# Two tiles on one load of the branch B and gate slabs, layer 1 route weights cast DRAM to DRAM, the second tile's x loaded once

## The chip, the cores and the metric

The kernel runs on all 8 cores of one Trainium2 chip. Each core works through two sequences of 4096 tokens of its own; nothing is exchanged between cores. The metric is device time in microseconds of the slowest core.

## The reference, cut to what matters

`x` is 16 x 4096 x 1024 in f32. An input LayerNorm is followed by two layers of this form:

```
h = x @ W_in + b_in          # columns: q | k | v | gate_A | u_B | v_B | gate_B | route_A | route_B
y_a = sliding_window_attention(q, k, v, sinks) * silu(gate_A)      # window 128, 8 query heads, 2 kv heads
y_b = gelu(u) * (tril(W_s) @ LN(gelu(v_B)) + b_s) * silu(gate_B)   # chunks of 128 positions
m   = sigmoid(route_A) * (y_a @ P_A) + sigmoid(route_B) * (y_b @ P_B)
x   = LN(alpha * x + m @ W_out + b_out)
```

W_in has 4864 columns, y_a and y_b are 512 wide, everything else 1024.

## The kernel before

**Tiles and stages.** A tile is 512 tokens; a core has 16. A stage is one layer on one tile, and the 32 stages go in groups of four: tile 0 layer 0, tile 1 layer 0, tile 0 layer 1, tile 1 layer 1, then tiles 2 and 3 in the same way. The residual of the two tiles in work is kept in `xres[:, 0..1]` (f32). `xbf` is the normalised tile in bf16, token by token; `transposes` turns it on TensorE into `xT` (feature by feature) and ScalarE empties the bank with gain and bias. All projections read `xT`.

**Order in a stage.** For each stage s: `region_out(s - 1)` (the output projection of the stage before, 64 matmuls of 512 columns), `region_mid(s)` (the slabs VB for v_B, U for u_B, GB for gate_B, GA for gate_A, with the spatial gating between), `region_attn(s)` (the four route slabs RA, RA+1, RB, RB+1, with the attention in between), `region_pb(s)` (y_b @ P_B, and the transposes of the next stage's x), `region_q(s + 1)`, `region_pa(s)`, `region_kv(s + 1)`. Ahead of stage 0 stand the LayerNorm and transposes of tile 0, `region_q(0)` and `region_kv(0)`.

**Hooks.** Small pieces of work are hung on points of this order: `("u", 2)` is behind the third column block of U, `("r", i)` behind the i-th of 16 route blocks. `resid_hooks` brings x of a tile into `xres` (again, from DRAM), normalises it there and applies gain and bias (`ln_gb`: two multiplies and two adds a quarter, on GpSimd for two quarters). `third_hooks` does `ln_gb` for the stage before last during `region_out`, all four quarters on GpSimd, and stores `y` after layer 1. `lnin_parts` loads x of the next layer 0 tile into the small buffer `stg`, two quarters at a time, for the bf16 copy. `load_scratch`, `sgu_mask`, `sgu_consts` prepare the spatial weights of a layer in `tRa` (layer 0) or `tRb` (layer 1); `load_bout` and `resid_bias` fold b_out into a bias row through the attention's `PT` buffer.

**Weights.** A slab is 128 x 4096 (512 KB for KV, half of that width). They lie in DRAM as f32 (`wpk`) and go through `ring`, four slots in the order `slab_seq`: `release()` frees the oldest and issues the load four places on. The first uses of a slab are loaded from `wpk` by GpSimd's DMA queue, which casts to bf16; in the use that `STORE_AT` names, SP stores the bf16 slab to `ws` in DRAM once it has landed; every later use is a plain bf16 load from `ws` by SP. SP, GpSimd and the others take their instructions in program order, so a store that waits on SP holds what is behind it. Before, layer 0's Q to GA are loaded as f32 twice (stored at the second), the rest of layer 0 once; layer 1's Q to GB twice, GA to RB+1 three times, the rest once.

**Waits.** The program tracks readers and writers by key and puts the semaphore waits in itself; the matmuls, activations and tensor operations are recorded through helpers, so in the rows most carry the helper's line (L247 matmul, L255 activation, L258 tensor-tensor, L268 scalar-tensor-tensor, L278 DMA, L459 and L791 transposes).

## Time and profile before

| what | us |
|---|---|
| median of 3 runs | 3795.09 |
| lowest, highest | 3656.33, 3887.52 |
| the profiled execution, its own time | 3662.12 |
| its span on the slowest core (core 0) | 3660.3 |
| spans of the other cores | 3622.6 to 3653.7 |
| TensorE busy, core 0 | 3432.9 (94%) |
| VectorE, ScalarE, GpSimd busy | 2397.0, 1827.6, 1259.2 |

The span runs from the first to the last instruction of a core in one profiled execution. "Granted clock" is the share of full speed that TensorE's clock had. A row of the timeline is a run of like instructions: start in us, length in us, engine, line, operation, output<-inputs, count, and in brackets the idle time ahead of it with what ended it.

### The profile page before, as it was taken

The numbers are of one execution on the slowest core, as the hardware profiler recorded it, in microseconds if no ns is written. First come the engines' busy times: TensorE is split into PE (matmuls) and PEld (weight loads), VectorE is DVE, ScalarE is ACT, GpSimd is POOL, SyncE is SP. The second block draws the span as 40 slices with busy tenths as digits, with TensorE's granted clock in tenths as the row PEclk, the third lists the DMA queues.
The fourth block names the chain that finished last, engine by engine and source line by source line (L and its number), as shares of the span: only waits on it lengthen the run. The fifth ranks groups of instructions, "written<-read, shape, count | busy, mean of one in ns | idle before, by whom it ended". The sixth has DMA issues, their size and how long they took to land.

```text
span 3660.3 us, 61621 instructions; the slowest of 8 cores (3622.6 to 3660.3 us)
## 1 busy us (share of the span) xinstructions
PE 3432.9 (94%) x18320; PEld 1604.3 (44%) x18320; DVE 2397.0 (65%) x5120; ACT 1827.6 (50%) x4068; POOL 1259.2 (34%) x1169
## 2 busy tenths in 40 slices
PE   5788889999999999999999999999999999999997
PEld 2333434444444444444444444444444444444443
DVE  3545656666666666766667666667666667666666
ACT  3444454554554545554454554454555554565543
POOL 1214223442333432433333323343233443242443
PEclk9899999999999999999999999999999999999998
DMA  8995975437455344444454444544445434444342
GB/s 172 187 223 102 192 174 196 164 114 213 146 188 184 133 156 148 168 174 150 146 182 148 162 143 172 177 162 151 149 140 196 171 141 148 152 174 177 133 148 89
DMA packets 99111, 589.82 MB, mean 161 GB/s; under 512 B 11234, under 2 KB 11490, under 8 KB 42212
## 3 DMA queue, kind: packets, MB, share of 16 engines
q1 hardware_dynamic: 91156, 536.39, 41.6%
q0 software_dynamic: 7056, 49.29, 8.9%
q8 instruction: 158, 2.59, 0.3%
q14 instruction: 165, 1.35, 0.1%
q10 hardware_dynamic: 576, 0.20, 0.0%
HBM read 573.25 MB, written 61.87 MB: 174 GB/s over the span
## 4 chain that ended last, share of the span: by engine, by line
PE 77%; DVE 6%; DMA 6%; ACT 4%; issue 4%; POOL 2%; SPq 0%; DVEq 0%; POOLq 0%; ACTq 0%
PE ps L247 74%; DMA ring<-wpk 3%; DVE xres L258 3%; ACT Pq L765 2%; POOL Pq L258 2%; PE ps L459 2%; PE ps L791 2%; DVE tRa L268 1%; ACT tRa L255 1%; ACT xT L255 1%; DMA stg<-x 1%; POOL xres L258 1%; DMA tRb<-bs 1%; DMA xres<-x 1%; DMA PT<-bout 0%
## 5 line engine op out<-in xcount | busy, mean ns | idle before, releaser
L247 PE MATMUL ps<-xT,ring 128*128 128x512 bf16 x8448 | 1957.5, 382 | 40.7 <-DMA ring<-wpk 29.0
L247 PEld LDWEIGHTS ps<-xT,ring 128*128 128x128 bf16 x8448 | 819.9, 98 | 1013.8 <-issue 98.1
L258 POOL TENSOR_TENSOR xres<-xres,gb 128x512 f32<-128x512 f32 x636 | 834.0, 1315 | 69.5 <-POOL xres L258 1.1
L258 POOL TENSOR_TENSOR Pq<-Pq,rcp 128x512 bf16<-128x512 bf16 x256 | 261.4, 1042 | 1393.0 <-DVE rcp L778 1393.0
L765 ACT ACTIVATE Pq<-ps,nmx 128x128 bf16<-128x128 f32 x1024 | 370.7, 374 | 320.7 <-DVE nmx L268 313.3
L247 PE MATMUL ps<-ring,tRb 128*128 128x512 bf16 x2048 | 455.6, 384 | 48.2 <-DVE tRb L258 38.6
L247 PEld LDWEIGHTS ps<-ring,tRb 128*128 128x128 bf16 x2048 | 199.7, 99 | 294.1 <-issue 64.9
L247 PE MATMUL ps<-ring,xT 128*128 128x512 bf16 (+1 forms) x2048 | 304.3, 299 | 0.0
L255 ACT ACTIVATE xres<-xres,sm_p 128x1024 f32<-128x1024 f32 (+1 forms) x132 | 157.8, 1209 | 282.1 <-DVE sm_p L268 278.8
L247 PE MATMUL ps<-gaT,ring 128*128 128x512 bf16 x1024 | 236.5, 383 | 30.2 <-DVE tRa L268 27.7
L268 DVE SCALAR_TENSOR_TENSOR xres<-xres,ps 128x512 f32<-128x512 f32 x256 | 175.1, 684 | 130.4 <-PE ps L247 124.1
L758 DVE TENSOR_REDUCE nmx<-ps 128x2 f32<-128x256 f32 x512 | 217.7, 425 | 54.6 <-DVE ps L755 2.3
L247 PE MATMUL ps<-gbT,ring 128*128 128x512 bf16 x1024 | 252.0, 379 | 0.0
L258 POOL TENSOR_TENSOR sm_p<-sm_p,neghalf 128x2 f32<-128x2 f32 (+1 forms) x66 | 45.8, 693 | 571.6 <-DVE sm_p L262 562.4
L255 ACT ACTIVATE xbf<-xres,sm_p 128x1024 bf16<-128x1024 f32 x64 | 79.1, 1236 | 294.4 <-DVE sm_p L268 294.4
L268 DVE SCALAR_TENSOR_TENSOR tRb<-tRb,ps 128x512 bf16<-128x512 bf16 x256 | 173.8, 684 | 73.9 <-PE ps L247 34.3
L755 DVE COPY_PREDICATED ps<-upper,ps 128x256 f32<-128x256 uint16 x496 | 208.7, 421 | 20.5 <-PE ps L247 20.4
L765 ACT ACTIVATION_READ_ACCUMULATOR Pq<-ps,nmx 128x1 f32 x1024 | 216.4, 211 | 0.0
L247 PEld LDWEIGHTS ps<-ring,xT 128*128 128x128 bf16 x2048 | 160.1, 98 | 128.2
L268 DVE SCALAR_TENSOR_TENSOR tRa<-tRa,ps 128x512 bf16<-128x512 bf16 x256 | 174.1, 680 | 58.8 <-PE ps L247 58.7
L255 ACT ACTIVATE xT<-ps,cs 128x512 bf16<-128x512 bf16 x256 | 184.7, 773 | 52.2 <-PE ps L459 51.0
L247 PE MATMUL ps<-kpad,qT 128*128 128x512 bf16 x512 | 195.4, 382 | 11.8 <-ACT Pq L765 9.9
(91 smaller groups left out, 3626.9 us busy)
## 6 DMA issues: line engine op xcount, KB each, us to landing
ring<-ws SPq DMA_DIRECT2D x371, 1024.0 KB, 5.9
ring<-wpk POOLq DMA_DIRECT2D x45, 1024.0 KB, 15.5
xres<-x SPq DMA_DIRECT2D x64, 512.0 KB, 7.8
stg<-x SPq DMA_DIRECT2D x60, 512.0 KB, 6.3
y<-xres SPq DMA_DIRECT2D x60, 512.0 KB, 5.5
ws<-ring SPq DMA_DIRECT2D x26, 1024.0 KB, 12.8
ring<-ws SPq DMA_DIRECT2D x28, 512.0 KB, 4.6
gb<-gbr SPq DMA_DIRECT2D x6, 512.0 KB, 16.0
```

What stands on the lines that cost most here:

```text
L247: P.add("pe", lambda e: e.matmul(out, lhsT, rhs, start=start, stop=stop), reads, writes)
L255: P.add("act", lambda e: e.activation(out=out, in_=in_, func=func, **kw), reads, writes)
L258: P.add(eng, lambda e: e.tensor_tensor(out=out, in0=in0, in1=in1, op=op), reads, writes)
L268: P.add("dve", lambda e: e.scalar_tensor_tensor(out=out, in0=in0, scalar=s, in1=in1, op0=op0, op1=op1), reads, writes)
L459: P.add("pe", (lambda o, i: lambda e: e.transpose(out=o, in_=i, identity=ident_bf[:]))(o, i), (("xbf", j), ("ident",)), (("ps", BX),))
L755: P.add("dve", lambda e: e.copy_predicated(out=o[:, :, 1, :], mask=upper[:].bitcast(mybir.dt.uint16).rearrange("p (h k) -> p h k", h=2), d ...
L758: P.add("dve", lambda e: e.tensor_reduce(out=nmx[:, q, 2 * c:2 * c + 2], in_=o[:, :, 1, :], axis=mybir.AxisListType.X, op=ALU.max, negate= ...
L765: P.add("act", (lambda hk: lambda e: e.activation(out=Pq[:, q, hk * 4 + c, :], in_=o[:, hk, 1, :], func=AF.Exp, scale=0.125, bias=nmx[:, q ...
L791: P.add("pe", (lambda h: lambda e: e.transpose(out=psP[:, h * 128:(h + 1) * 128], in_=Pq[:, q, h, :], identity=ident_bf[:]))(h), (("Pq", q ...
```

## The change

- The first two stages share one load of VB, U, GB and GA: `region_mid_pair(0)` runs VB and U for tile 0, VB and U for tile 1, then GB and GA for both, each slab held in its slot until both tiles have read it. Stage 1 has no `region_mid`. For this, `xT`, `gaT` and `gbT` exist twice, and the second tile's normalised v and its u lie in `tRa`.
- x of tile 1 is loaded once, into `xres[:, 1]`, after the KV slab has landed; its LayerNorm is hung on VB and U of tile 0, its transposes on U of tile 0 instead of stage 0's `region_pb`.
- GpSimd waits for x of tile 0 before it issues the first weight load.
- Layer 1's RA, RA+1, RB, RB+1 and PB are cast from `wpk` to `ws` in DRAM by five DMAs on GpSimd's queue in stage 1 (`precast`), and are bf16 loads from their first use. Layer 1's VB, U, GB, GA are stored in their first use, Q and KV in their second as before. Layer 0's VB, U, GB and GA have their second use, as f32 with the store, in stage 4.
- `load_bout` goes through `stg` in place of `PT`; `load_scratch`, `load_rows`, `resid_bias` and the later parts of `region_out(0)` are hung on other points.

```
-    xT = sb("xT", [128, 8, 512], BF16)
+    xT2 = [sb("xT%d" % i, [128, 8, 512], BF16) for i in range(2)]
...
-    gaT = sb("gaT", [128, 4, 512], BF16)
+    gaT2 = [sb("gaT%d" % i, [128, 4, 512], BF16) for i in range(2)]
...
-    gbT = sb("gbT", [128, 4, 512], BF16)
+    gbT2 = [sb("gbT%d" % i, [128, 4, 512], BF16) for i in range(2)]
...
-    PTK = tuple(("PT", q, kb) for q in range(2) for kb in range(2))
-    bo = PT[:].rearrange("p a b h k -> p (a b h k)").bitcast(F32)
...
-        dma("sp", bo[:, l * 1024:(l + 1) * 1024], bout_d[l].partition_broadcast(128), (), (PTK[l],), ("c_bo", l))
...
+        dma("sp", stg[:, l, :], bout_d[l].partition_broadcast(128), (), (("stg", l),), ("c_bo", l))
...
-        stt(gb[:, i, :], bo[:, l * 1024:(l + 1) * 1024], 1.0 / ALPHA, ALU.mult, gb[:, i, :], ALU.add,
-            (PTK[l], ("gb", i)), (("gb", i),))
+        stt(gb[:, i, :], stg[:, l, :], 1.0 / ALPHA, ALU.mult, gb[:, i, :], ALU.add,
+            (("stg", l), ("gb", i)), (("gb", i),))
...
-        slab_seq += [(l, k) for k in (S_VB, S_U, S_GB, S_GA, S_RA, S_RA + 1, S_RB, S_RB + 1, S_PB)]
+        if s != 1:
+            slab_seq += [(l, k) for k in (S_VB, S_U, S_GB, S_GA)]
+        slab_seq += [(l, k) for k in (S_RA, S_RA + 1, S_RB, S_RB + 1, S_PB)]
...
-    STORE_AT.update({(1, k): 0 if k >= S_PB else 1 if k < S_GA else 2 for k in range(N_SLAB)})
+    STORE_AT.update({(1, k): -1 if S_RA <= k <= S_PB else 1 if k < S_VB else 0 for k in range(N_SLAB)})
...
-        dma("pool", o, wpk[l, s][:, 0:w], (), RK(slot), ("ringc", slot))
+        first = tuple(("xres", 0, j) for j in range(4)) if n == 0 else ()
+        dma("pool", o, wpk[l, s][:, 0:w], first, RK(slot), ("ringc", slot))
         if use_no[n] == STORE_AT[l, s]:
             dma("sp", ws[l][s][:, 0:w], o, RK(slot), (("cvt", l, s),), ("cst", l, s))
+
+    def precast(l, s):
+        dma("pool", ws[l][s], wpk[l, s], (), (("cvt", l, s),), ("pc", l, s))
...
-    def fm_tile(slot, col, pool, w=512):
-        b = next_bank(pool)
+    def fm_tile(s, slot, col, pool, w=512):
+        b, xT = next_bank(pool), xT2[s % 2]
         sl = slab8(slot, w)
         for kc in range(8):
             mm(ps[b][:], sl[:, kc, col * 128:(col + 1) * 128], xT[:, kc, :], kc == 0, kc == 7,
-               RK(slot) + (("xT", kc),), (("ps", b),))
+               RK(slot) + (("xT", s % 2, kc),), (("ps", b),))
         return b
...
-        hook(hooks, ("vb", 2), lambda: ln_bias("p", 2))
-        for i, (k, f) in enumerate(((("vb", 3), to_bf), (("u", 0), second), (("u", 2), to_bf), (("gb", 0), second))):
+        at = (("vb", 2), ("vb", 3), ("u", 0), ("u", 2), ("gb", 0))
+        if s == 0:
+            at = (("r", 0), ("r", 1), ("r", 4), ("r", 8), ("r", 12))
+        hook(hooks, at[0], lambda: ln_bias("p", 2))
+        for i, (k, f) in enumerate(zip(at[1:], (to_bf, second, to_bf, second))):
             hook(hooks, k, (lambda f, j: lambda: f(j))(f, 2 + i // 2))
...
-            if s > 0:
+            if s > 1:
...
-    def region_mid(s, hooks):
+    def mid_parts(s, hooks, tag="", alias=False):
+
         t, l = stages[s]
-        slot = acquire(l, S_VB)
-        sl = slab8(slot)
+        gaT, gbT, xT, sp = gaT2[s % 2], gbT2[s % 2], xT2[s % 2], s % 2
+        if alias:
+            vnh_, uT_ = tRa[:, 0:4, :], tRa[:, 4:8, :]
+            vk, uk = [("tRa", m) for m in range(4)], [("tRa", m) for m in range(4, 8)]
+        else:
+            vnh_, uT_ = vnh[:], uT[:]
+            vk, uk = [("vnh", j) for j in range(4)], [("uT", c) for c in range(4)]
+
+        def run(k, i):
+            run_hooks(hooks, (tag + k, i))
 
...
+        def part_vb(slot):
...
+        def part_u(slot):
+            for c in range(4):
+                b = fm_tile(s, slot, c, "W")
+                act(uT_[:, c, :], ps[b][:], AF.Gelu_apprx_tanh, (("ps", b), ("cs",)), (uk[c],), bias=bfm(l, B_U + c))
...
+        def part_gb(slot):
...
+        def part_ga(slot):
...
+    def region_mid(s, hooks):
+        for k, part in zip((S_VB, S_U, S_GB, S_GA), mid_parts(s, hooks)):
+            part(acquire(stages[s][1], k))
+            release()
+
+    def region_mid_pair(s, hooks):
+
+        one, two = mid_parts(s, hooks), mid_parts(s + 1, hooks, "2", True)
+        l = stages[s][1]
+        sv, su = acquire(l, S_VB), acquire(l, S_U, 1)
+        one[0](sv)
+        one[1](su)
+        two[0](sv)
         release()
-        slot = acquire(l, S_GA)
-        for c in range(4):
-            b = fm_tile(slot, c, "W")
-            act(gaT[:, c, :], ps[b][:], AF.Silu, (("ps", b), ("cs",)), (("gaT", c),), bias=bfm(l, B_GA + c))
-            sgu(c)
-            if c >= 1:
-                ybm(c - 1)
-            run_hooks(hooks, ("ga", c))
-        ybm(3)
+        two[1](su)
         release()
+        for i, k in ((2, S_GB), (3, S_GA)):
+            slot = acquire(l, k)
+            one[i](slot)
+            two[i](slot)
+            release()
...
-            elif s + 1 < NS:
-                transposes(m // 2, 2 * stages[s + 1][1])
+            elif 0 < s < NS - 1:
+                transposes(m // 2, s + 1)
...
-    lo, st_, ap_ = lnin_parts(0)
+
+    def x_norm(s, j0):
+        buf = stages[s][0] % 2
+        k = "i%d" % buf
+        for j in (j0, j0 + 1):
+            ln_stats(k, j, xres[:, buf, j, :], ("xres", buf, j))
+        ln_rstd(k, j0, EPS)
+        ln_bias(k, j0)
+
+    def x_apply(s, j):
+        buf = stages[s][0] % 2
+        ln_apply("i%d" % buf, j, xbf[:, j, :], ("xbf", j), xres[:, buf, j, :], ("xres", buf, j))
+
     for j0 in (0, 2):
-        for j in (j0, j0 + 1):
-            ln_stats("i0", j, xres[:, 0, j, :], ("xres", 0, j))
-        ln_rstd("i0", j0, EPS)
-        ln_bias("i0", j0)
-        for j in (j0, j0 + 1):
-            ln_apply("i0", j, xbf[:, j, :], ("xbf", j), xres[:, 0, j, :], ("xres", 0, j))
+        x_norm(0, j0)
+        x_apply(0, j0)
+        x_apply(0, j0 + 1)
     load_vbb(0)
     load_vbb(1)
-    load_scratch(0)
     issue_load()
     issue_load()
+    load_scratch(0)
+    for j in range(4):
+        dma("sp", xres[:, 1, j, :], x_d[512 + j * 128:512 + (j + 1) * 128, :], RK(1), (("xres", 1, j),), ("xr", 1, j))
...
-    lo(0)
-    lo(1)
-
-    pre = {}
-    hook(pre, ("q", 3), lambda: st_(0))
-    region_q(0, pre)
+
...
-    ap_(0)
-    ap_(1)
-    lo(2)
-    lo(3)
...
         if s == 0:
-            hook(hooks, ("vb", 3), lambda: (load_rows(0), load_rows(1), load_bout(0)))
+            hook(hooks, ("vb", 1), lambda: x_norm(1, 0))
+            hook(hooks, ("vb", 3), lambda: x_norm(1, 2))
+            for j in range(4):
+                hook(hooks, (("vb", 2), ("vb", 3), ("u", 0), ("u", 0))[j], (lambda j: lambda: x_apply(1, j))(j))
+                hook(hooks, (("u", 1), ("u", 2), ("u", 3), ("u", 3))[j], (lambda j: lambda: transposes(j, 1))(j))
             hook(hooks, ("u", 1), lambda: sgu_consts(0))
-            hook(hooks, ("u", 3), lambda: load_scratch(1))
-            hook(hooks, ("gb", 3), lambda: resid_bias(0))
-            hook(hooks, ("ga", 1), lambda: sgu_mask(1))
-            hook(hooks, ("ga", 3), lambda: sgu_consts(1))
+            hook(hooks, ("2vb", 0), lambda: load_scratch(1))
+            hook(hooks, ("2u", 0), lambda: (load_rows(0), load_rows(1), load_bout(0)))
+            hook(hooks, ("2gb", 0), lambda: sgu_mask(1))
+            hook(hooks, ("2gb", 2), lambda: sgu_consts(1))
+            hook(hooks, ("2ga", 1), lambda: resid_bias(0))
         if s == 1:
-            for i in range(2, 6):
-                hook(hooks, ("u", i - 2), (lambda i: lambda: load_rows(i))(i))
-            hook(hooks, ("u", 2), lambda: load_bout(1))
-            hook(hooks, ("ga", 1), lambda: resid_bias(1))
+            for i in range(2, 4):
+                hook(hooks, ("r", 2 * i - 4), (lambda i: lambda: load_rows(i))(i))
+            hook(hooks, ("r", 4), lambda: load_bout(1))
+            hook(hooks, ("q", 2), lambda: resid_bias(1))
+            for i, k in enumerate((S_RA, S_RA + 1, S_RB, S_RB + 1, S_PB)):
+                hook(hooks, (("r", 1), ("r", 5), ("r", 9), ("r", 13), ("pb", 3))[i], (lambda k: lambda: precast(1, k))(k))
+        if s == 2:
+            for i in range(4, 6):
+                hook(hooks, ("u", i - 4), (lambda i: lambda: load_rows(i))(i))
...
-        if is_lnin(s):
+        if s > 0 and is_lnin(s):
...
-        region_mid(s, hooks)
+        if s == 0:
+            region_mid_pair(s, hooks)
+        elif s > 1:
+            region_mid(s, hooks)
```

In the lines left out, `xT`, `gaT`, `gbT` and their keys get the index s % 2, and the bodies of `part_vb`, `part_u`, `part_gb`, `part_ga` are those of the old `region_mid`.

## Rows read from the trace of the kernel before

**Rows 1.** Spans of the cores, with the mean granted TensorE clock.
```profile
core 0: 3660.3 us, clock 0.984
```

**Rows 2.** Busy times by stretch, core 0, cut where `region_out` starts; last: clock, DMA share, GB/s.
```profile
35.30:170.40 135.10, 111.74 (x600) 53.92 (x598) 66.61 (x146) 59.18 (x132) 30.58 (x36) 0.91 0.90 172
170.40:309.30 138.90, 113.43 (x572) 51.23 (x573) 74.17 (x157) 59.14 (x129) 27.32 (x29) 0.91 0.80 193
309.30:437.20 127.90, 111.83 (x572) 51.11 (x572) 69.54 (x156) 57.43 (x127) 38.22 (x44) 0.92 0.79 149
437.20:563.20 126.00, 110.21 (x572) 50.72 (x572) 73.18 (x164) 55.35 (x125) 41.65 (x43) 0.93 0.74 176
563.20:674.10 110.90, 106.36 (x572) 49.69 (x573) 78.40 (x164) 56.76 (x127) 45.01 (x39) 1.00 0.49 175
...
785.80:901.20 115.40, 109.17 (x572) 50.77 (x572) 69.94 (x156) 57.57 (x127) 35.10 (x36) 0.97 0.66 177
901.20:1008.60 107.40, 105.77 (x572) 49.88 (x572) 72.09 (x164) 55.02 (x125) 32.93 (x32) 1.00 0.41 152
```

**Rows 3.** Timeline of TensorE, core 0, 35 to 500 us, rows with idle time before them.
```profile
75.37 3.57 PE L247 MATMUL ps<-xT,ring 128*128 128x512 bf16 x8 [4.90 <-ACT uT L255]
...
102.27 2.05 PE L247 MATMUL ps<-tRb 128*128 128x128 f32 x8 [16.43 <-DMA tRb<-bs]
...
178.75 14.27 PE L247 MATMUL ps<-ring,tRb 128*128 128x512 bf16 x56 [6.49 <-DMA ring<-wpk]
...
247.24 0.59 PE L247 MATMUL ps<-kpad,qT 128*128 128x512 bf16 x1 [9.87 <-ACT Pq L765]
...
309.31 15.58 PE L247 MATMUL ps<-ring,tRb 128*128 128x512 bf16 x64 [2.98 <-DVE tRb L258]
...
349.00 11.03 PE L247 MATMUL ps<-xT,ring 128*128 128x512 bf16 x40 [9.43 <-DMA ring<-wpk]
...
428.18 4.65 PE L247 MATMUL ps<-gaT,ring 128*128 128x512 bf16 x12 [5.06 <-DVE tRa L268]
...
442.24 13.93 PE L247 MATMUL ps<-ring,tRb 128*128 128x512 bf16 x56 [3.12 <-DMA ring<-wpk]
...
481.80 11.19 PE L247 MATMUL ps<-xT,ring 128*128 128x512 bf16 x40 [10.95 <-DMA ring<-wpk]
```

**Rows 4.** Timeline of GpSimd, core 0, after two of the output projections.
```profile
333.20 5.52 POOL L258 TENSOR_TENSOR xres<-xres,gb 128x512 f32<-128x512 f32 x4
338.67 1.15 POOL L278 DMA_DIRECT2D ring<-wpk  x2
...
696.45 5.50 POOL L258 TENSOR_TENSOR xres<-xres,gb 128x512 f32<-128x512 f32 x4
```

**Rows 5.** The page's DMA queues: packets, MB, share of 16 engines.
```profile
q1 hardware_dynamic: 91156, 536.39, 41.6%
q0 software_dynamic: 7056, 49.29, 8.9%
```

**Rows 6.** The start: timelines of VectorE and TensorE, and a DMA issue to landing.
```profile
21.16 0.69 DVE L424 BATCH_NORM_STATS2 st<-xres 128x6 f32<-128x512 f32 x1 [4.46 <-DMA xres<-x]
...
35.33 10.88 PE L247 MATMUL ps<-xT,ring 128*128 128x512 bf16 x40
...
47.83 0.38 PE L247 MATMUL ps<-vbb,row 128*128 128x512 bf16 x1
...
ring<-wpk POOLq DMA_DIRECT2D x1, 1024.0 KB, 15.5
```

**Rows 7.** Timeline of TensorE, core 0: an undisturbed output projection.
```profile
674.11 13.97 PE L247 MATMUL ps<-ring,tRb 128*128 128x512 bf16 x64 [1.26 <-DVE tRb L258]
```

**Rows 8.** DMA issues, us to landing: the load of 159.26, and all of 89 to 215.
```profile
ring<-wpk POOLq DMA_DIRECT2D x1, 1024.0 KB, 19.4
...
ring<-wpk POOLq DMA_DIRECT2D x10, 1024.0 KB, 14.5
```

**Rows 9.** Busy times of core 5 in the stretch of its seventh stage.
```profile
757.80:865.50 107.70, 105.97 (x573) 49.85 (x573) 69.70 (x156) 57.29 (x127) 35.08 (x36) 1.00 0.69 190
```

More of the change, by code:

```diff
@@ new lines, in part_gb @@
+        def part_gb(slot):
+            for c in range(4):
+                b = fm_tile(s, slot, c, "W")
+                act(gbT[:, c, :], ps[b][:], AF.Silu, (("ps", b), ("cs",)), (("gbT", sp, c),), bias=bfm(l, B_GB + c))
+                tt("dve", uT_[:, c, :], uT_[:, c, :], gbT[:, c, :], ALU.mult, (uk[c], ("gbT", sp, c)), (uk[c],))
+                run("gb", c)
+        def part_ga(slot):
+            for c in range(4):
+                b = fm_tile(s, slot, c, "W")
+                act(gaT[:, c, :], ps[b][:], AF.Silu, (("ps", b), ("cs",)), (("gaT", sp, c),), bias=bfm(l, B_GA + c))
+                sgu(c)
+                if c >= 1:
+                    ybm(c - 1)
+                run("ga", c)
+            ybm(3)
@@ L740, in region_attn @@
     def region_attn(s, hooks):
         t, l = stages[s]
+        gaT = gaT2[s % 2]
         first = t % SEQT == 0
```

92 lines of the change are left out of this document (42 added, 50 removed).

## The prediction

> **What bounds the kernel now.** I read the spans of all cores first: core 0 is the slowest, its span is 3660.3 us and the execution around it 3662.12 us [rows 1]; the other seven have 3622.6 to 3653.7. The median of the three runs shown, 3795.09 us, is far above the lowest (3656.33 us), and the profiled run lies beside the lowest; my sum is made against 3662.12 us and speaks of runs like it.
>
> Then I cut the span at the starts of the output projections (`region_out`), one slice for each stage [rows 2]. What to see: from 563 us on, a layer 0 stage takes 110.9 us and an undisturbed layer 1 stage 107.4 us with TensorE busy for nearly all of it, clock 1.00, DMA share 0.41 to 0.49. That part is TensorE's own work, and the change gives it the same work. The first stages are longer: 135.1, 138.9, 127.9, 126.0 us, DMA share 0.74 to 0.90, clock 0.91 to 0.93. A seventh stage (785.8 to 901.2) has 115.4 us. So everything this change can win lies in the excess of those stages and in the 35.3 us ahead of the first projection.
>
> The third view is TensorE's timeline, its rows with idle time ahead of them [rows 3]. It names the excess: 4.90 us on an activation that stood behind the second tile's x, 16.43 us on the scratch load of layer 1 (`load_scratch(1)`, queued on SP behind a store), 6.49 us on an output slab, 9.87 us on the softmax (in fact VectorE stood in `resid_bias(1)`, waiting for the b_out row), 9.43 and 10.95 us on the gate_B slab of stages 2 and 3, 5.06 and 3.12 us at the end of stage 2. After a long wait the matmuls are slow for some microseconds: 40 of them take 11.03 us at 349.00 where the 64 of [rows 7] take 13.97, so 8.7 for 40. The granted clock there is at the lower of its two levels, 1.2 instead of 2.4 GHz; that costs 2.3 us more for such a wait.
>
> Why the gate_B slab is late stands in GpSimd's timeline [rows 4]: the load is issued from GpSimd's queue because it casts f32 to bf16, and `third_hooks` has put 16 multiplies and adds of 1.3 us ahead of it; they end at 338.7, 14 us after the projection's end (309.31 + 15.58 = 324.9), and only then the load goes out. The same backlog is there in later stages (it ends at 701.95, 27.8 us after that stage's projection began), but loads issued from SP don't stand behind it.
>
> **Prices.** The two big DMA queues [rows 5]: the casting queue moved 49.29 MB in 8.9% of the span, 326 us, so a 1.05 MB slab takes 6.9 us of all 16 engines; the other moved 536.39 MB in 41.6%, 1523 us, so 3.0 us for such a slab, load or store. A slab loaded as f32 and stored is thus 10 us of DMA for 7 to 9 us of matmuls.
>
> **The change, part by part.**
>
> *Start.* GpSimd now waits for all of x (tile 0) before it issues the first weight load. Today the last quarter of x reaches VectorE at 21.16 and the first projection starts at 35.33 [rows 6], 14.2 us of LayerNorm and transposes later. Alone, 2.1 MB of x cost 6 us at the price above plus some 4 us of issue and landing, say 11. The first slab then lands 10 to 15 us later (15.5 today beside everything else, [rows 6]), at 21 to 26; LayerNorm and transposes end at 25.5. I take 26.3: minus 9 us. Bounds: minus 12 (x at 9) and 0 (the slab comes late by what x gains).
>
> *The paired first stages.* VB, U, GB and GA are loaded once for both tiles, so four f32 loads (28 us of DMA) leave stage 1, its `region_mid` stands in stage 0, and four 0.5 MB loads of x fall away. From the first projection to the second `region_out` is 274.0 us now (35.3 to 309.3). Undisturbed it would be: 12.5 us q and kv (35.3 to 47.8, [rows 6]), plus 110.9 less 14.0 for the projection that stage 0 doesn't have [rows 2, 7], plus 110.9: 220.3. What stays above that: the f32 matmuls of `sgu_consts`, 3 us; the second tile's transposes, bunched in U, where each round waits for ScalarE to empty the one bank, 4 us; slow clock at the start, 2 us (10.88 for 40 matmuls at 35.33, not 8.7); the wait for the second output slab at the end of stage 0. For that last one nothing changes in stage 0's tail: same slabs, all f32 and stored, GpSimd's same multiplies ahead of the loads, landing 19.4 us after issue [rows 8]; 6.5 plus 2 of clock today, and I take 7, since two stores are done earlier. The scratch of layer 1 goes out behind nothing but x of tile 1: its 16.43 us go, and so do the 9.87 us, since b_out goes to `stg` 60 us ahead of its use. Next late in their place is x of tile 1: SP waits for the KV slab to land before it issues it, at about 28, and VectorE wants it at about 43 (two quarters of VB into the stage), in order ahead of the PSUM work; today's such wait was 4.90, so 0 to 5, inside the bounds.
>
> *Precasts.* Five DRAM-to-DRAM casts of 1.05 MB go through GpSimd's queue in stage 1, ahead of the f32 slabs Q, KV, VB, U, GB in the same queue. No row shows such a transfer. From below: 6.9 us each (it reads what a cast load reads); from above 10 (a load plus a store). I take 10, since it also writes DRAM. From attention of stage 1 to the landing of stage 2's GB are 66 us (as 104.3, behind the f32 matmuls of the 102.27 row, to 170.4 in stage 0), 14 for the projection and 24 to the landing (issue 14, landing 10.3, 338.67 to 349.00): 104. DMA work in it: 31 for the casting loads, 18 for six bf16 slabs, 6 for two stores, 5 for rows, 50 for precasts: 110. So 6 us too many, and with 6.9 nothing. I add 6. By the Trainium skill, HBM Reference, section Specifications, each core of a pair has about 358 GB/s; an estimate from that for 2.1 MB read and 1.05 written is 8.8 us, with which the sum would be 6 us lower.
>
> Pair total: 220.3 + 3 + 4 + 2 + 7 + 6 = 242.3, gain 31.7. Bounds: 45 (no tail wait, no precast cost) and 15.
>
> *Stage 2.* Excess 20.5 over 107.4. GB and GA are still f32 loads behind GpSimd's backlog: 9.43 + 2.3 stay. RA to PB come from the precast copies through SP, so SP isn't held by their stores and x of the next tiles goes out in time: the 5.06 and its clock go, the 3.12 shrinks. Gain 7; bounds 2 and 12.
>
> *Stage 3.* All slabs but the old f32 ones (VB to RB) are now bf16 through SP. Excess 18.6, of it 0.6 stays: gain 18, at least 12.
>
> *Stage 4.* VB, U, GB, GA of layer 0 had been stored in stage 1; now their second use is here, and so is the f32 load with its store. GB and GA stand behind GpSimd's backlog exactly as in [rows 4]: issue 14 us after the projection, landing some 10 later, wanted 15 after it. A new wait of 9.4 plus 2.3 of clock: plus 12, bounds 6 and 15. Behind it on SP stand the stores and then y and x of later tiles, with 20 us to spare.
>
> *Stage 6.* GA and RA to RB were f32 a third time. Core 0 loses 8 us there (115.4 against 107.4), core 5 none (107.70, [rows 9]). Gain 8 on core 0, bounds 0 and 8.
>
> Doubled xT, gaT and gbT cost nothing: their banks and the order of the matmuls stay, and nothing waited for these buffers in the steady stages.
>
> Sum: -9 - 31.7 - 7 - 18 + 12 - 8 = -61.7, so 3662.1 - 61.7 = 3600, 1.7% faster.
>
> **The rivals.**
> (a) *The saturated queue keeps more*: at 159 us a load took 19.4 us to land where 14.5 is the median [rows 8]; if stage 1 with its precasts stays like that, the Q1, KV1, VB, U slabs each come a few microseconds late (4 x 5 = 20), and the start gains nothing (9). 3600 + 29 = 3629. For it speaks 110 us of work in 104; against it that four loads of 28 us are gone. The Trainium skill, DMA: Bandwidth & Descriptors, section Queues, rings and completion order, says that each engine goes round-robin between its queues packet by packet; by that the bf16 slabs take double their time beside precasts and the casting loads bear the rest, which would be this rival's side; no row of before has the mixture.
> (b) *More goes than I say*: tail wait, precast cost, stage 2's end and part of stage 4's wait vanish because the DMA engines have air: 7 + 6 + 5 + 6 = 24 less, 3576. For it: the load of 338.67 landed in 10.3 us, not 14.5, and after the change it meets less traffic. Against it: what holds GB back is GpSimd's backlog, which stays.
> (c) *Slower*: the DRAM-to-DRAM casts are slow in themselves. In order in GpSimd's queue they hold Q1, KV1, VB, U and GB. The work of the 104 us is 60 + 5P; the gain is gone where that exceeds 104 by the 62 won and the 6 already added, at P of about 22 us, and at 35 us each the time is 3600 + 125 = 3725. It decides in stage 1 alone. Nothing speaks for such a price but that no row shows one: a store into DRAM costs the engines 3 us.
> (d) *It doesn't do what it says*: the paired part ends later than 105 us (today attention starts at 104.3), because the second tile's x or the b_out row holds VectorE. Then 15 of the 32 are lost: 3615. It falls inside the main range.
>
> **How the numbers follow.** Forecast with (d) 0.52, (a) 0.20, (b) 0.22, (c) 0.06. Bounds of the terms together reach from 3570 to 3640; that leaves out (c) and the edges of the others. No change and 2% (about what a measurement of this kernel can tell, 73 us) lie close to the forecast: faster by over 2% needs 3589 or less, which is (b) and a quarter of the forecast's own: 0.34. Slower by over 2%: 0.05. Within: 0.61.
>
> **What would show it.** First projection near 26; attention of stage 0 near 105 with no wait for tRb; 16.43 and 9.87 gone; second `region_out` near 268.6 (26.3 + 242.3); GB wait of 9 in stages 2 and 4, none in 3; stage 6 at 107.4. The prediction is wrong if precasts take over 20 us of the queue each, if stage 1 shows waits on ring slabs over 5 us, or if steady stages change their 110.9 and 107.4.

## The result, and the profile after

Over six runs each the changed kernel takes 3642.20 us (median), the kernel before 3654.86 us: ratio 0.9963, 95% interval 0.9946 to 0.9980. That is 0.4% faster where 1.7% was forecast, and just outside the range of 3570 to 3640 us. The profiled execution took 3643.0 us. Ratios (here with medians of 3640.6 and 3653.2 us) leave out the executions in which one die ran at a lower clock, and experiment 9 the cores of that die; where an experiment had too few others for an interval, its lowest time is given and the argument rests on the stretches of its profile.

Spans of the changed kernel's cores, slowest and fastest:

```profile
core 0: 3641.4 us, clock 0.987
...
core 6: 3619.5 us, clock 0.991
```

The span of core 0 fell from 3660.3 [rows 1] to 3641.4 us, by 18.9. (The medians differ by 12.7, since the profiled run of before lay 7 us above its median.) Core 0 again, cut where `region_out` starts, the first stretch from the first projection; columns as in [rows 2]:

```profile
31.60:192.10 160.50, 140.53 (x746) 66.95 (x745) 83.75 (x179) 70.20 (x148) 31.66 (x37) 0.95 0.76 156
192.10:301.50 109.40, 82.36 (x425) 37.78 (x426) 57.57 (x130) 45.44 (x110) 23.79 (x26) 0.89 0.91 182
301.50:423.50 122.00, 108.70 (x575) 50.41 (x572) 72.38 (x156) 57.49 (x127) 41.87 (x43) 0.96 0.78 187
423.50:532.10 108.60, 106.13 (x573) 49.83 (x574) 72.06 (x163) 54.97 (x125) 28.56 (x29) 1.00 0.53 182
532.10:663.20 131.10, 109.72 (x573) 50.30 (x574) 79.36 (x164) 57.47 (x127) 51.74 (x46) 0.93 0.63 181
663.20:774.80 111.60, 106.48 (x572) 49.55 (x572) 76.10 (x156) 59.06 (x129) 44.36 (x38) 1.00 0.46 166
774.80:882.20 107.40, 105.75 (x572) 49.89 (x572) 69.73 (x156) 57.24 (x127) 32.29 (x31) 1.00 0.40 142
```

Set against [rows 2] and [rows 6], stretch by stretch: the first projection starts 3.7 us earlier; from there to the second `region_out` 269.9 us instead of 274.0, minus 4.1; stage 2 minus 5.9; stage 3 minus 17.4; stage 4 **plus 20.2**; stage 6 minus 8.0. The sum is -18.9, the difference of the spans. Of the 42.8 us that are missing to the forecast's 61.7, the paired stages lack 27.6 (4 us instead of 32), stage 4 lacks 8.2 (it costs 20 instead of 12) and the start 5.3. The second row is where to look first: TensorE is busy for 82.36 of 109.40 us, with the DMA engines at 0.91.

Core 0 is one of eight. Cut in the same way, the means of all cores move by -4.3 (start), -8.1 (the pair), **+1.3** (stage 2), -15.9 (stage 3), +17.5 (stage 4) and -3.2 us (stage 6). Stage 2 got shorter on three cores only; on cores 1, 3, 5 and 6 its output projection waits 3.5 to 8.3 us for its second slab, a load of SP's queue for which TensorE did not wait before (core 3):

```profile
289.76 10.47 PE L247 MATMUL ps<-ring,tRb 128*128 128x512 bf16 x41 [8.28 <-DMA ring<-ws]
```

TensorE's timeline of core 0, rows with idle time ahead of them, one for each place:

```profile
59.30 0.26 PE L464 MATMUL ps<-ident_bf,xbf 128*128 128x128 bf16 x1 [4.44 <-ACT xbf L255]
...
66.87 0.27 PE L464 MATMUL ps<-ident_bf,xbf 128*128 128x128 bf16 x1 [5.69 <-ACT xbf L255]
...
199.53 1.01 PE L247 MATMUL ps<-ring,tRb 128*128 128x512 bf16 x2 [5.53 <-DMA ring<-wpk]
...
267.29 1.86 PE L247 MATMUL ps<-gbT,ring 128*128 128x512 bf16 x4 [15.86 <-DMA ring<-ws]
...
289.36 8.75 PE L247 MATMUL ps<-gaT,ring 128*128 128x512 bf16 x32 [3.71 <-DMA ring<-ws]
...
339.91 11.36 PE L247 MATMUL ps<-xT,ring 128*128 128x512 bf16 x40 [9.79 <-DMA ring<-wpk]
...
570.55 8.67 PE L247 MATMUL ps<-xT,ring 128*128 128x512 bf16 x32 [9.82 <-DMA ring<-wpk]
...
595.01 3.21 PE L247 MATMUL ps<-xT,ring 128*128 128x512 bf16 x8 [6.95 <-DMA ring<-ws]
```

The 16.43, 9.87 and 10.95 us of [rows 3] are gone. New are, from above: two waits of stage 0 on the second tile's `xbf`; 15.86 and 3.71 us on slabs of P_B and P_A that come from `ws`, while the precasts run; and two waits in stage 4, the gate_B slab (foreseen) and RA (not foreseen). The 9.79 of stage 2 is the 9.43 of [rows 3], unchanged as forecast.

**The slab that took 47 us.** The chain that ended last has one piece for x of tile 1 and one for P_A's slab (start, length, what):

```profile
29.41 25.31 DMA xres<-x
...
242.07 47.05 DMA ring<-ws
```

A load of 1.05 MB costs 3.0 us of the engines [rows 5]; this one is 47.05 us under way. The one before it, P_B's, for which TensorE waits the 15.86 us, goes out at 222.89 and takes nearly as long:

```profile
ring<-ws SPq DMA_DIRECT2D x1, 1024.0 KB, 44.3
```

The queues of core 0 from 224 to 230 us, while a precast runs (packets, MB, share of 16 engines):

```profile
q0 software_dynamic: 20, 0.66, 94.8%
q1 hardware_dynamic: 21, 0.08, 7.1%
```

The casting queue moves 0.66 MB in 20 packets, 33 KB each; SP's queue (P_B's slab and rows of gains and b_out) 0.08 MB in 21 packets, 3.8 KB each. Equal numbers of packets, very unequal bytes. From 256 to 262 us, while both slabs are under way, it is the same:

```profile
q0 software_dynamic: 19, 0.56, 75.7%
q1 hardware_dynamic: 22, 0.11, 9.0%
```

The Trainium skill, DMA: Bandwidth & Descriptors, section Queues, rings and completion order, says that an engine takes turns between its queues packet by packet; these rows agree, and they add the size: whoever has the big packets gets the bandwidth. Landings from 214 to 306 us (count, size, median us from issue to landing):

```profile
ring<-ws SPq DMA_DIRECT2D x5, 1024.0 KB, 19.1
ws<-wpk POOLq DMA_DIRECT2D x5, 1024.0 KB, 17.0
```

The five slabs of SP's queue in the first line took 9.0 to 47.1 us.

The price of a precast comes from the page of the profile: 6.7% of 3641.4 us is 244 us for 35.65 MB, which is 29 slabs' worth of f32 loads (27 whole, 4 of half width) and 5 precasts.

```profile
q0 software_dynamic: 4704, 35.65, 6.7%
```

29 slabs at 6.93 us (326 us for 47, [rows 5]) are 201; 43 are left, 8.6 us for each precast (0.6 either way, as both shares are rounded), if the other loads cost what they did before. The estimate of 8.8 from the Trainium skill, HBM Reference, section Specifications, agrees with that.

**Stage 0.** GpSimd's timeline of core 0:

```profile
13.55 1.30 POOL L278 DMA_DIRECT2D ring<-wpk  x2 [11.78 <-DMA xres<-x]
14.86 0.75 POOL L258 TENSOR_TENSOR sm_i<-sm_i,neghalf 128x2 f32<-128x2 f32 x1
...
40.73 0.56 POOL L278 DMA_DIRECT2D ring<-wpk  x1 [13.59 <-PE ps L247]
55.32 0.53 POOL L278 DMA_DIRECT2D ring<-wpk  x1 [14.03 <-PE ps L247]
55.87 0.72 POOL L258 TENSOR_TENSOR sm_v<-sm_v,neghalf 128x2 f32<-128x2 f32 x1
```

At 55.32 a slab load goes out after 14.03 us of waiting. The profile puts it down to TensorE, but TensorE left that slot long before; the last thing to come is the last quarter of x of tile 1, issued at 29.41 and landed at 54.72. The change makes the four loads of x "read" ring slot 1, so that they start after the KV slab has landed; by the program's own bookkeeping they are then readers of the slot, and GA's load into it waits until they are done. Behind that load, in GpSimd's order, stand the `sm_v` and `sm_i` powers of two LayerNorms, and behind these the transposes. VectorE itself never waited for x of tile 1: it takes the first statistics at 49.51, straight behind its work on v, and then stands 4.47 us for GpSimd's `sm_i`. From the first wait on `xbf` on the clock is at its lower level (1.2 instead of 2.4 GHz) for most of 17 us:

```profile
59.30:76.00 16.70, 8.65 (x48) 5.18 (x48) 7.05 (x17) 9.11 (x12) 1.38 (x2) 0.62 0.26 41
```

**Stage 4.** SP's timeline of core 0:

```profile
539.06 40.96 SPq L278 DMA_DIRECT2D ws<-ring  x4
580.11 2.62 SPq L278 DMA_DIRECT2D y<-xres  x3
582.93 1.03 SPq L278 DMA_DIRECT2D ring<-ws  x1
```

SP stands for 40.96 us in the four stores of VB, U, GB and GA, the last of which waits for GA's late landing; then it issues y; only at 582.93 the bf16 load on which TensorE waits 6.95 us.

### The profile page after: what moved, and what is told of

Its sections match the earlier page's. It is cut to its first block, busy times and chain, and to the rows that moved or that the text cites. A ratio compares the mean times of both kernels' runs of the same rounds, so it can differ in the third digit from the quotient of the medians.

```text
span 3641.4 us, 61583 instructions; the slowest of 8 cores (3619.5 to 3641.4 us)
## 1 busy us (share of the span) xinstructions
PE 3423.3 (94%) x18320; PEld 1601.9 (44%) x18320; DVE 2395.2 (66%) x5120; ACT 1823.9 (50%) x4065; POOL 1250.3 (34%) x1156
## 3 DMA queue, kind: packets, MB, share of 16 engines
q0 software_dynamic: 4704, 35.65, 6.7%
## 4 chain that ended last, share of the span: by engine, by line
PE 78%; DVE 6%; DMA 5%; issue 4%; ACT 4%; POOL 2%; SPq 0%; DVEq 0%; POOLq 0%; ACTq 0%
PE ps L247 75%; DVE xres L258 3%; DMA ring<-wpk 2%; DMA ring<-ws 2%; POOL Pq L258 2%; ACT Pq L805 2%; PE ps L831 2%; PE ps L464 2%; DVE tRa L268 1%; ACT tRa L255 1%; DMA xres<-x 1%; ACT xT L255 1%; DVE tRb L258 0%; POOL xres L258 0%; DVE rcp L818 0%
## 5 line engine op out<-in xcount | busy, mean ns | idle before, releaser
L247 PE MATMUL ps<-gbT,ring 128*128 128x512 bf16 x1024 | 252.4, 380 | 15.9 <-DMA ring<-ws 15.9
## 6 DMA issues: line engine op xcount, KB each, us to landing
ring<-wpk POOLq DMA_DIRECT2D x27, 1024.0 KB, 12.6
```

What stands on the lines that cost most here:

```text
L247: P.add("pe", lambda e: e.matmul(out, lhsT, rhs, start=start, stop=stop), reads, writes)
```

## Experiments

**1. Precasts in columns.** Each DRAM-to-DRAM cast becomes four DMAs of 1024 columns, so that rows, and with them the packets, are shorter. A load from `ws` waits for all four.

```
-            dma("sp", o, ws[l][s][:, 0:w], (("cvt", l, s),), RK(slot), ("ring", slot))
+            cv = (("cvt", l, s),) + tuple(("cvt", l, s, i) for i in range(4))
+            dma("sp", o, ws[l][s][:, 0:w], cv, RK(slot), ("ring", slot))
...
     def precast(l, s):
-        dma("pool", ws[l][s], wpk[l, s], (), (("cvt", l, s),), ("pc", l, s))
+        w = 4096 // 4
+        for i in range(4):
+            c = slice(i * w, (i + 1) * w)
+            dma("pool", ws[l][s][:, c], wpk[l, s][:, c], (), (("cvt", l, s, i),), ("pc", l, s), batch=True)
```

> Each precast is split into four DMAs of 1024 columns, with the same bytes. Theory A (turns by packet): the DRAM-to-DRAM cast moves some 33 KB in a packet and the bf16 slabs 8 KB, both queues get turns packet by packet, so the slab that SP issues among the precasts takes 47.1 us to land. With rows of 2 KB written, packets become small: that slab lands within 20 us, the 15.86 us wait ahead of the PB matmuls of stage 1 falls under 3 us, stage 1 (109.4 us) goes to 92 or less, the kernel to about 3625. Theory B (sum of work): the DMA engines simply have too much to do in stage 1; same bytes, so the waits stay (15.86 and 3.71 within 3 us) and stage 1 stays at 106 to 112.

Measured: 3637.88 us, ratio 0.9960 (0.9945 to 0.9975). The slab comes: landings of core 4 from 214 to 306 us.

```profile
ring<-ws SPq DMA_DIRECT2D x4, 1024.0 KB, 14.2
ws<-wpk POOLq DMA_DIRECT2D x16, 256.0 KB, 32.7
...
ring<-wpk POOLq DMA_DIRECT2D x1, 512.0 KB, 37.3
```

Over all cores the slowest slab of SP's queue in stage 1 takes 12.6 to 18.7 us to land, where after has 32.4 to 53.0. The casting queue's packets have shrunk to 1.8 KB (236 to 242 us, core 4):

```profile
q0 software_dynamic: 314, 0.57, 94.3%
```

But stage 1 takes 97.1 to 110.6 us over the cores, where after has 92.9 to 111.3: nothing won. The wait has moved to the KV slab, in the queue of the casts themselves (TensorE, core 4):

```profile
291.79 3.57 PE L247 MATMUL ps<-xT,ring 128*128 128x512 bf16 x8 [15.36 <-DMA ring<-wpk]
```

This holds on every core: in after TensorE's longest wait of stage 1 (5.5 to 24.4 us) is for a slab of SP's queue on all eight, here (11.5 to 16.4 us) for a casting load on all eight. So the size of the packets decides which queue starves, as expected; that stage 1 wins 17 us by it is refuted. With 0.98 of the DMA engines taken (core 4, 189 to 297 us) someone has to wait.

**2. No precasts at all.** RA to PB of layer 1 are loaded as f32 and stored in their first use, stage 2.

```
-    STORE_AT.update({(1, k): -1 if S_RA <= k <= S_PB else 1 if k < S_VB else 0 for k in range(N_SLAB)})
+    STORE_AT.update({(1, k): 1 if k < S_VB else 0 for k in range(N_SLAB)})
```
(and the five hooks of `precast` are gone)

> The precasts are taken out; layer 1's RA to PB are loaded as f32 and stored in their first use, in stage 2. Both theories: stage 1 loses its waits and goes to about 89 us (from 109.4). Theory A as well as B: stage 2 (122.0 us) gets five f32 loads with stores and grows to 126 to 130, as before the change (127.9). Net gain over the changed kernel 10 to 16 us, about 3628. If instead stage 1 stays above 100 us, the precasts are not what held it.

Measured: 3650.59 us, ratio 0.9975 (0.9955 to 0.9995). Stages 1 and 2 of core 4:

```profile
189.80:282.10 92.30, 81.45 (x417) 36.83 (x425) 61.78 (x131) 45.54 (x110) 24.37 (x24) 0.94 0.55 160
282.10:434.10 152.00, 113.29 (x561) 51.15 (x572) 72.22 (x156) 57.58 (x127) 42.20 (x46) 0.87 0.90 191
```

Stage 1 falls to 87 to 94 us on all cores, from a mean of 102: the precasts cost it about 12 us, the forecast had 6. But stage 2 grows to 143 to 152 us, far over the expected 126 to 130. I had taken stage 2 of before as the measure; there RA to RB+1 were f32 loads without a store. Load and store together fill that stage (DMA share 0.90). In the mean of the cores stage 1 wins 12 us and stage 2 loses 22, and the whole is 8 us slower than with precasts (3648.2 against 3640.6, medians as they go with the ratios; the intervals overlap). By the stretches the precasts pay for themselves; they are only crowded.

**3. x of tile 1 is no reader of the slot.** A key of its own instead of the slot's.

```
-    dma("pool", o, wpk[l, s][:, 0:w], first, RK(slot), ("ringc", slot))
+    dma("pool", o, wpk[l, s][:, 0:w], first, RK(slot) + (("landed", n),), ("ringc", slot))
...
-    dma("sp", xres[:, 1, j, :], x_d[512 + j * 128:512 + (j + 1) * 128, :], RK(1), (("xres", 1, j),), ("xr", 1, j))
+    dma("sp", xres[:, 1, j, :], x_d[512 + j * 128:512 + (j + 1) * 128, :], (("landed", 1),), (("xres", 1, j),), ("xr", 1, j))
```

> The loads of tile 1's x still wait for the KV slab to land, but by a key of their own, not as readers of its ring slot. Theory C (false reader): in the changed kernel GpSimd stood 14.03 us at the GA load, which overwrites that slot and so had to wait for x to land, and the LayerNorm's rstd behind it held ScalarE, VectorE and TensorE (waits 4.44, 1.35, 5.69 us ahead of tile 1's transposes). Now GpSimd issues it when the KV slab has been read, at about 43 us, and the stretch from the first projection to the spatial-gate matmuls of tile 1 shortens by 6 to 10 us; kernel about 3634. Theory D (late x): x itself lands at 54.8 us, shared with scratch, VB and U; then the waits only move and the stretch shortens by 0 to 4 us.

Measured: 3643.74 us, ratio 0.9978 (0.9964 to 0.9992), no gain over after. GpSimd now issues GA's load ten microseconds earlier (core 0):

```profile
45.21 0.54 POOL L278 DMA_DIRECT2D ring<-wpk  x1 [2.96 <-PE ps L247]
```

That shows the false reader. The first stretch is 154.3 us in the mean of the cores, from 156.4: 2 us. The wait of 4.44 us falls to 0.90, that of 5.69 stays:

```profile
64.29 0.27 PE L464 MATMUL ps<-ident_bf,xbf 128*128 128x128 bf16 x1 [5.74 <-ACT xbf L255]
```

The rest lies in the LayerNorm of the last two quarters itself, and not in a late x: all of x had landed by 51.2 us (29.4 plus at most 21.8), but its statistics are hung behind the last block of VB, so VectorE takes v's there first and x's only at 58.35:

```profile
57.16 0.69 DVE L706 BATCH_NORM_STATS2 st<-vbg 128x6 f32<-128x512 f32 x1 [1.31 <-ACT vbg L255]
...
58.35 0.69 DVE L428 BATCH_NORM_STATS2 st<-xres 128x6 f32<-128x512 f32 x1
```

From there a chain of statistics, power and apply over three engines ends at 65.3. So neither theory holds whole: the false reader is real, and what is behind it is the order of the hooks. An edit that moves them was not run.

**4. Layer 0's gates stored in stage 0.** GB and GA are stored at once and are plain bf16 loads from stage 4 on.

```
-    STORE_AT = {(0, k): 0 if k >= S_RA else 1 for k in range(N_SLAB)}
+    STORE_AT = {(0, k): 0 if k >= S_GB else 1 for k in range(N_SLAB)}
```

> Layer 0's GB and GA are stored to DRAM in their first use, in stage 0, so they are bf16 loads through SP in stage 4; VB and U stay as they are. Stage 4 (131.1 us: waits 9.82 on GB, 0.66 on GA, 6.95 on RA, which SP issues only after it has stood in the store of GA) goes to 111 to 113 us. The rival is that part of the 20 us is y and x traffic or GpSimd's backlog by other ways: then 118 or more. Stage 0 gets two stores, 6 us of DMA, in a stretch that isn't full: 0 to 3 us. Kernel about 3624.

Measured: 3620.08 us (lowest of four; spans up to 3618.3). Stage 4 takes 111.1 or 111.2 us on every core, from 125 to 131; core 7:

```profile
531.10:642.20 111.10, 106.49 (x573) 49.63 (x574) 79.04 (x164) 56.75 (x127) 50.59 (x44) 1.00 0.63 198
```

GB's wait and RA's went together. The stores cost nothing where they are now: the first stretch is 152.4 to 158.7 us, as before the edit.

**5. The three mends in one** (experiments 1, 3 and 4).

> Precasts in four columns each, x of tile 1 no reader of the ring slot, layer 0's GB and GA stored in stage 0, together. By the single runs stage 4 goes to 111.1 us (20 less on core 0), the stretch to the second output projection gains 2, and stage 1 keeps its 97 to 110 us because its waits only changed queue: 4.4 and 15.4 us on the cast loads of Q and KV that stand behind the precasts in GpSimd's queue. Sum about 3616. If small packets and the early stores add to each other instead, stage 1 falls under 95 on all cores and the kernel to 3605.

Measured: 3618.41 us (lowest of five; spans up to 3616.8), as expected. One line says what is left, TensorE of core 6 in stage 1:

```profile
289.24 3.57 PE L247 MATMUL ps<-xT,ring 128*128 128x512 bf16 x8 [16.67 <-DMA ring<-wpk]
```

**6. Two of the casts in stage 0.** In experiment 4 the DMA engines were nearly idle from 70 to 80 us (share 0.01), while stage 1 has 0.9. On top of the three mends:

```
+    hook(hooks, ("u", 1), lambda: precast(1, S_RA))
+    hook(hooks, ("2vb", 1), lambda: precast(1, S_RA + 1))
...
-    for i, k in enumerate((S_RA, S_RA + 1, S_RB, S_RB + 1, S_PB)):
-        hook(hooks, (("r", 1), ("r", 5), ("r", 9), ("r", 13), ("pb", 3))[i], (lambda k: lambda: precast(1, k))(k))
+    for i, k in enumerate((S_RB, S_RB + 1, S_PB)):
+        hook(hooks, (("r", 1), ("r", 5), ("r", 9))[i], (lambda k: lambda: precast(1, k))(k))
```

> As the three mends, but the precasts of RA and RA+1 go to stage 0, where the DMA share is 0.62, 0.01 and 0.30 in the three stretches of 10 us from 60 on, and those of RB, RB+1 and PB to route blocks 1, 5 and 9 of stage 1, so none stands ahead of the KV load. Theory B (amount of DMA work in its place): stage 1 loses 20 us of transfers and falls to 85 to 90 us on every core, gain 12 to 18 us over the three mends, about 3600. If it is not the amount but the five DRAM-to-DRAM writes as such, 2 of 5 go and stage 1 stays above 97.

Measured: 3611.06 us, ratio 0.9879 (0.9860 to 0.9898). Stage 1 is 87.3 to 93.8 us on all cores; core 0 again, to be held against the 109.40 of after:

```profile
195.40:289.20 93.80, 80.07 (x425) 36.77 (x426) 59.71 (x130) 45.33 (x110) 28.62 (x33) 0.95 0.90 188
```

Against experiment 5, on which this stands, the mean of stage 1 falls by 15 us (105.3 to 90.4). The first stretch pays for part of it, 161.8 us in the mean instead of 153.5: VectorE of core 0 now stands in `resid_bias(0)` for the b_out row (3.66 us in after).

```profile
128.68 1.22 DVE L268 SCALAR_TENSOR_TENSOR gb<-stg,gb 128x1024 f32<-128x1024 f32 x1 [8.84 <-DMA stg<-bout]
```

**7. The same with unsplit precasts.** The edit of experiment 1 is undone in experiment 6.

> As the run with two casts in stage 0, but each precast is one DMA again (packets of some 33 KB). Theory A: the bf16 slabs that SP issues among three precasts still get few turns; one lands after 25 us or more and stage 1 has a wait on a slab of SP's queue of 3 to 12 us, 92 to 100 us in all. Theory B: with the same bytes in the same places nothing differs from the split run by over 2 us.

Measured: 3615.28 us, ratio 0.9888 (0.9861 to 0.9916). Stage 1 is 83.4 to 103.3 us, mean 94.7, against 90.4. Core 6, a wait of TensorE:

```profile
266.99 1.87 PE L247 MATMUL ps<-gbT,ring 128*128 128x512 bf16 x4 [15.19 <-DMA ring<-ws]
```

and its landings from 214 to 270 us:

```profile
ring<-ws SPq DMA_DIRECT2D x3, 1024.0 KB, 31.9
```

Core 6 of experiment 6 has 12.1 us there. So whole rows starve SP's slabs again: the slowest in stage 1 takes 27.7 to 43.7 us on the eight cores, 12.7 to 18.8 in experiment 6, and TensorE waits 14 to 15 us for one on three cores, 3 to 9 on four more, where experiment 6 has no such wait of 1 us. Over the whole kernel the two intervals overlap, and the worth of the split stays unproven.

**8. Stage 2's multiplies later.** In experiment 6, GpSimd's gains and biases of two quarters are hung behind the gate_B load instead of ahead of it ([rows 4]).

```
-        if s > 1:
+        if s == 2:
+            third_hooks(0, hooks, (("out", 0), ("out", 1), ("u", 0), ("u", 2)))
+        if s > 2:
             third_hooks(s - 2, hooks)
```

> As the run with two casts in stage 0, and in stage 2 the gains of two quarters (eight multiplies and adds on GpSimd) are hung behind the first and third block of U instead of the output projection, so that the casting loads of GB and GA are issued about 3 us after the projection, not 14. The GB wait of stage 2 (9.8 us, with 2.3 of slow clock) goes, stage 2 falls from 122 to about 110 us, the kernel to about 3590. If the DMA engines are what is late there, the wait stays above 4 us.

Measured: ratio 0.9847 (0.9820 to 0.9874), lowest 3598.53 us, spans up to 3597.8. Stage 2 of all cores 109.6 to 111.8 us, from 118 to 123; core 4:

```profile
290.20:402.00 111.80, 105.48 (x561) 49.76 (x572) 74.44 (x156) 57.52 (x127) 42.20 (x43) 1.00 0.89 209
```

This version beats both kernels, by 1.5% and (0.9847 / 0.9963) by about 1.2%.

**9. The bias row later.** In experiment 8, `resid_bias(0)` moved into stage 0's routes.

```
-    hook(hooks, ("2ga", 1), lambda: resid_bias(0))
+    hook(hooks, ("r", 10), lambda: resid_bias(0))
```

> As the run before it (three mends, two casts in stage 0, late gains in stage 2), with the addition of b_out to the bias row of layer 0 hung behind route block 10 instead of the fourth part of GA. There VectorE stood 8.84 us for the b_out row in the run with two casts in stage 0 (TensorE 3 to 13 us behind it), since the row's load had been queued on SP behind the store of RA. The wait ahead of attention goes under 1 us, the stretch to the second output projection shortens by 4 to 8 us, the kernel to about 3590. If it is the DMA work of the two casts and not this wait, the stretch keeps its 158 to 169 us.

Measured: lowest 3595.22 us (a second run 3595.78). Cores 4 to 7 are read. Their first stretch is 153.1 to 155.1 us, from 158 to 169 in experiment 8; core 4:

```profile
32.20:185.50 153.30, 139.26 (x747) 66.50 (x744) 83.81 (x179) 70.10 (x148) 36.27 (x45) 0.97 0.94 189
```

The wait for the output slab at the end of stage 0 is 5.6 to 8.0 us in turn (2.7 to 5.4 in experiment 8). Stage 1 can be compared on cores 4 and 5 alone, since cores 6 and 7 show a granted clock of 0.81 there with TensorE busy for 91 of 99 us: 96.9 and 89.2 us, against 88.7 and 92.5. The two stretches together are 250.1 and 243.6 us on these two cores, 258.0 and 255.3 in experiment 8; the whole kernel shows 3 us, lowest against lowest, and whether those are real is open.

**10. Late multiplies alone, in the kernel before.** The edit of experiment 8 for stages 2, 3 and 6, and nothing of the change.

```
-        if s > 1:
+        if s in (2, 3, 6):
+            third_hooks(s - 2, hooks, (("out", 0), ("out", 1), ("u", 0), ("u", 2)),
+                        (("vb", 0), ("vb", 1), ("u", 1), ("u", 3)))
+        elif s > 1:
             third_hooks(s - 2, hooks)
```

> The kernel before the change, with nothing but the gains of two quarters (eight multiplies and adds on GpSimd) moved from the output projection to behind blocks of U in stages 2, 3 and 6. If GpSimd's backlog is the cause of the GB waits (9.43 and 10.95 us on core 0, 2.3 of slow clock each), they go under 3 us and the kernel gains 18 to 26 us, about 3632, more than the whole change brought (13). If the DMA engines are what is late, with shares of 0.79 and 0.74 there, the waits keep over 5 us each and the gain is under 10.

Measured: 3637.47 us, ratio 0.9949 (0.9933 to 0.9966): moving eight operations in each of three stages gave as much as the whole change (the intervals overlap). Stage 2 of core 0 takes 116.7 us instead of 127.9, stage 6 107.3 instead of 115.4, and stage 3 117.4 instead of 126.0, where the 10.95 us of [rows 3] has become:

```profile
462.64 10.48 PE L247 MATMUL ps<-xT,ring 128*128 128x512 bf16 x39 [2.57 <-DMA ring<-wpk]
```

GpSimd issues the load ten microseconds before the 338.67 of [rows 4]:

```profile
328.52 1.15 POOL L278 DMA_DIRECT2D ring<-wpk  x2
```

**11. No wait for x.** In the changed kernel, GpSimd issues the first slab at once.

```
-    first = tuple(("xres", 0, j) for j in range(4)) if n == 0 else ()
+    first = tuple(("xres", 0, j) for j in range(4)) if n == -1 else ()
```

> The changed kernel without GpSimd's wait for x of tile 0 ahead of the first weight load; only the start is looked at. My theory of the start: alone, x lands at 12.8 us, but GpSimd's rstd of the first half then stands behind that wait and two DMA issues, so the first half's LayerNorm isn't hidden: first projection at 31.6, of the 8.3 us won on x only 3.7 stay. Without the wait the start is as before the change, 34.5 to 37 us. The rival is that scratch and x of tile 1 coming later had made the start faster: then it is 31 to 33 without the wait too.

Measured: 3643.16 us, and the first projection at 34.8 to 39.3 us over the cores, 36.56 on core 0, against 31.60. So the wait is worth some 5 us at the start. But the whole takes what after's profiled execution took, 3643.0: the slowest core is another one (core 5, whose stage 1 takes 111.8 us where that of core 4 takes 93.3), and in a single execution that spread covers 5 us. Here the second half's LayerNorm ends late (ScalarE, core 0):

```profile
25.46 2.37 ACT L255 ACTIVATE xbf<-xres,sm_i 128x1024 bf16<-128x1024 f32 x2 [9.35 <-DVE sm_i L268]
```

## Why the prediction was right or wrong, point by point

**Start, forecast minus 9, measured minus 3.7.** x was landed at 12.8 us instead of 21, as the mechanism said. The step that failed is "LayerNorm and transposes end at 25.5". I had carried over the tail of before, in which the first quarters were normalised while the last were in flight. With all four landing together, the reciprocal roots on GpSimd stand behind the wait and two DMA issues (13.55, then 14.86), VectorE stands 6.64 us for the first of them and takes the third quarter only at 15.82, and the chain is in the open: 18.8 us from the landing to the first projection, not 14.2. Without the wait it starts at 36.56 (experiment 11), so the wait itself was a gain.

**The pair, forecast minus 31.7, measured minus 4.1.** The missing 27.6 us lie on both sides of attention's start in stage 0. The forecast had it at 105 after a start at 26.3, 78.7 us; the trace has 123.2 after 31.6, 91.6 us, 12.9 too long. The waits on `xbf` are 11.5 of it (4.44, 1.35, 5.69), and the sum had nothing for them (its 4 us were for transposes that wait for ScalarE to empty the bank; that wait measured 1.7); the low clock around them is most of the rest. The step that failed here is "next late is x of tile 1, 0 to 5": VectorE did not wait for x at all. What holds the transposes is the false reader that GA's load and the LayerNorms queue up behind (experiment 3: real, but worth only 2 us), and a LayerNorm whose second half is hung too late behind VB. The other 14.7 us come behind attention: 163.6 forecast (242.3 less 78.7), 178.3 measured (301.5 less 123.2). In the mean of the cores the pair takes 258.7 us, and 245.5 without precasts (experiment 2), where the forecast has 242.3 and 236.3: 7 us too few for the casts, 9 us for the rest.

**Precasts, forecast plus 6, measured plus 13 in the mean of the cores.** This is the other step of the pair that failed. The price of one was well sized: 8.6 us, between my 6.9 and the 10 that I took. The argument "110 us of work in 104, so 6 too many" treats two queues as one pool of work that is served in the best order. They are not: the casts' 33 KB packets take the engines' turns, and slabs due soon come after 44 and 47 us. Undoing the precasts gave stage 1 some 12 us (experiment 2); moving two of them into stage 0 gave 15 there and cost stage 0 eight (experiment 6 against 5); splitting them gave nothing by itself (experiment 1). So it was both order and amount: with the amount unchanged the wait only changes queues. Rival (a) had the direction and came nearer in size (3629), but in part by luck: it named Q1, KV1, VB and U, loads of the casting queue, and TensorE waited for P_B, P_A and an output slab, of SP's; the start, which it gave nothing, won 3.7. Its last sentence, on turns packet by packet, pointed at the right queue, but double the time is less than was measured (44.3 and 47.05 us, where the quickest of the five took 9.0). What I held against it, four f32 loads fewer, left the engines at 0.91 in stage 1 all the same.

**Tail of stage 0, forecast 7.** 5.53 us of wait and 1.38 ahead of it: right.

**The 16.43 and 9.87 us** went as said. The b_out row is late again, 3.66 us on VectorE, and 8.84 when casts run beside it (experiment 6). "60 us ahead of its use" did not come out: on SP it stands behind a store, goes out at 100.68, is wanted at 120.9 and takes 23.7 us to land.

**Stage 2, forecast minus 7, measured minus 5.9. Stage 3, minus 18 and minus 17.4. Stage 6, minus 8 and minus 8.0.** Right on core 0, by the reasons given; the wait of stage 2 is there with 9.79 us, and experiments 8 and 10 show that the multiplies ahead of it on GpSimd cause it, as [rows 4] were read. For stage 2 core 0 was luck: in the mean of the cores it takes 1.3 us more than before, in the main because the starved output slab, which the forecast did not have, is waited for there on four of them. And the 8 us of stage 6 are not tied to the casts: the late multiplies of experiment 10 give them in the kernel before.

**Stage 4, forecast plus 12, measured plus 20.2.** The gate_B wait came as forecast (9.82). The step that failed is "behind it on SP stand the stores and then y and x of later tiles, with 20 us to spare": behind them stands RA's bf16 load too, and SP is held in the stores until 580 us. 6.95 us, with the low clock after it. Storing earlier removes both (experiment 4).

**Rivals.** (b) is refuted as a forecast: no air appeared in stage 1; yet its 3576 shows what lay there, since 3598 was reached with other edits. (c) is refuted: 8.6 us, not 22. (d) happened on top: attention starts at 123.2, not 105, though neither a late x nor the b_out row is most of it.

**Open.** The cause of the wait of 5.7 us on `xbf` in stage 0 is read from the trace and not tested by an edit. The wait for the output slab at stage 0's end was not taken apart. That cores differ by up to 18 us in stage 1 is in part a wait that falls behind the cut, into stage 2's projection; the rest is open. That the form of the casts starves SP's queue, with the issues in the same order, is shown by experiments 1 and 7 on all cores. Packet size and the number of DMAs changed together there; that it is the packets is what the rows at 224 and 256 us say. What it is worth in the time of the whole kernel isn't shown.

## What to carry to other kernels

When traffic is moved to a time when the DMA engines are already 90% busy, ask for each queue what is due next in it and what competes with it, not whether the sum of the work fits: here 6 us by the sum became 20 us of waits on core 0, 18 in the mean of the cores, and two of the casts cost the first stretch nothing in stage 0, where the share was low, once the small row that they delayed was wanted later (first stretch 153 to 155 us in experiment 9, 152 to 154 in experiment 5). When a transfer changes queue, form or place, list all that stands behind it in program order, on the issuing engine and among the readers that the program itself keeps; two surprises of this case, stores that held the next load and an x load that "read" a weight slot, were both there in the code. And look first for small work ahead of a big issue: eight small operations moved behind a load, in each of three stages, gave as much as the redesign.
